# GpSimd instead of VectorE adds up the sum of squares of the first input of an eight-core decoder kernel

## The chip, the cores and the metric

The kernel runs on all 8 cores of one Trainium2 chip. The metric is the device time in microseconds (us) of the slowest core. The kernel before took 1511.28 us, the median of 3 runs (1509.68 to 1513.49). The cores share nothing during the run: each computes its own set of tokens from its own copy of the inputs, so the slowest core alone sets the time.

## The reference, cut to what matters

The reference is a small decoder of two layers (mixer, cross attention and SwiGLU in each) of width 1024. The part that this case touches is its first step, an RMS norm in front of the first projection:

```python
def rms_norm(x, g):
    xf = x.astype(jnp.float32)
    y = xf * lax.rsqrt(jnp.mean(xf * xf, axis=-1, keepdims=True) + RMS_EPS)
    return (y * g.astype(jnp.float32)).astype(x.dtype)
...
        hp = rms_norm(xp, norm_mix[l])
...
            op, cp, kp, vp = even_mixer_prompt(hp, w_in_even[e], conv_w[e], sinks[e], w_out_even[e])
```

`even_mixer_prompt` begins with `h @ w_in`, whose columns are split into gates, inputs, queries, keys and values.

## The kernel before, in words

Tokens lie along the free dimension and features on the 128 partitions. The input of a core is 1024 features, that is `CH` = 8 chunks of 128 partitions, by `COLS` = 1164 columns of tokens. A chunk comes in two tiles, `x` with 596 columns and `xr` with 568.

Every matrix product is made of three, to keep float32 accuracy: weights and activations are each split into a high and a low part, and TensorE (PE) computes `w_hi*h_hi + w_hi*h_lo + w_lo*h_hi`. ScalarE (ACT) writes `w_hi` and the activations' high parts; GpSimd (POOL) writes `w_lo` (line 786), and VectorE (DVE) the activations' low parts (helper `low`, line 1232). Weights come in units of 128x1024 (some of 128x384). SyncE (SP) loads each unit into one of three `w_raw` slots and waits for `unit_lo` before it loads a slot again.

The order of the work is a list of steps, `steps`, made ahead by `schedule()`. Each engine walks the same list and does its own share of each step, in order; semaphores join them. The first eight steps are of kind `xin`, one for each chunk `n`:

- ACT waits for the chunk's DMA, then (`slot_free`, lines 1040 to 1043) from chunk 2 on for `lo_ready` of chunk n-2, because the squares go into two slots of `sqx`. It writes the squares of `x` and `xr` (lines 1108, 1109), then `h_hi` and `hr_hi` (line 1016 is the helper `copy`), and raises `hi_ready`. After the last chunk it makes `w_hi` of weight unit 1, and then that of unit 2.
- DVE (`finish`, line 1234 on) waits for `hi_ready`, then adds the squares to `ssum0` (`add_square`: a copy at line 1226 for chunk 0, an add at line 1229 for the other seven), then writes `h_lo` and `hr_lo` (line 1232) and raises `lo_ready`.
- PE makes the first product, the keys `k0`, chunk by chunk (`linear_by_chunk`, line 851): 12 matmuls for each chunk, each time it sees `lo_ready` of the chunk.

Behind it in the list stands the step `norm` with the name `mix0`: PE waits for `lo_ready` of the last chunk and multiplies `ssum0` by a matrix of ones, in three column tiles (line 968), which sums over the partitions. DVE turns the sums to means (line 1395), ACT takes the root (line 1124), DVE the reciprocal (line 1400), and then DVE evicts the finished key tiles scaled by it (line 1368). The PSUM banks that this frees let PE begin the next product, `v0` (line 837). POOL has only its constants (line 780) and one `w_lo` for each split weight unit to do, in the order of the units.

Of the kernel before, what the change touches and what calls it, by code (L numbers as in the profile page):

```python
# [24 lines left out]
ALU = mybir.AluOpType  # L25
ACT = mybir.ActivationFunctionType
# [4 lines left out]
CH = D // P  # L31
# [20 lines left out]
SLOTS = DENSE + AW  # L52
# [4 lines left out]
COLS = SLOTS + REST  # L57
# [516 lines left out]
def program(nc, dram):  # L574
    sc = schedule()
    steps, units = sc.steps, sc.units
    with ExitStack() as ctx:
        at = places(sc)
        buf = {name: nc.alloc_sbuf_tensor_at(name, shape, dt, offset=at[name]) for name, shape, dt, _, _ in buffers(sc)}
# [5 lines left out]
        turn_bank, mix_bank = bank(TURN_BANK), bank(MIX_BANK)  # L585
        names = ("unit_hi", "unit_lo", "tile_done", "freed", "sums_read", "hi_ready", "lo_ready", "rooted", "rs_ready", "scored", "peaked",
                 "biased", "exped", "normed", "turned", "turned_in", "mixed", "mix_hi", "mixed_out", "gated",
                 "bumped", "queried", "kept", "convolved", "sample_set", "dve_chain", "consts_set", "answered")
        sem = {n: ctx.enter_context(nc.semaphore(n)) for n in names}
        gate = ctx.enter_context(nc.semaphore("past_waits"))  # L590
        landed = [ctx.enter_context(nc.semaphore(f"unit_landed{i}")) for i in range(RAW)]
# [147 lines left out]
        def sums_of(name):  # L739
            return buf[norm_sums[name]]  # L740
# [36 lines left out]
        @block.gpsimd  # L777
        def _(pool):
            for name, value in (("ones", 1.0), ("zeros", 0.0), ("no_mask", 0.0), ("qd_swa", 0.0), ("qd_dil", 0.0), ("qd_ca", 0.0)):
                pool.memset(buf[name][:], value)  # L780
            pool.memset(buf["drawn"][:], 0.0).then_inc(sem["consts_set"], 1)
            for i, n in enumerate(sc.split_units):

                pool.wait_ge(sem["unit_hi"], i + 1)
                w = P * units[n][2]
                pool.tensor_tensor(buf["w_lo"][:, i % RING, 0:w], buf["w_raw"][:, n % RAW, 0:w],  # L786
                                   buf["w_hi"][:, i % RING, 0:w].bitcast(F32), ALU.subtract).then_inc(sem["unit_lo"], 1)

        @block.tensor
        def _(pe):  # L790
# [161 lines left out]
            for s in steps:  # L952
                if s.kind == "lin":
                    linear(s)
                elif s.kind == "norm":
                    if s.name == "mix0":
                        pe.wait_ge(loads["consts"], 16 * len(CONSTS))
                        pe.wait_ge(sem["consts_set"], 1)

                    pe.wait_ge(sem["lo_ready"], s.added)  # L960

                    if s.turns:
                        pe.wait_ge(sem["turned_in"], s.turns)
                    if s.mixes:
                        pe.wait_ge(sem["mixed_out"], s.mixes)
                    sums_read(s)
                    for (a, b), n in zip(s.tiles, SUM_BANKS):
                        pe.matmul(bank(n, P, b - a), buf["ones"][:], sums_of(s.name)[:, a:b], start=True, stop=True
                                  ).then_inc(sem["tile_done"], 1)
                elif s.kind == "turn":  # L970

                    pe.wait_ge(sem["freed"], s.need)
                    if s.group:
                        tile_free(s.group)
                    else:
                        if s.t:
                            pe.wait_ge(sem["turned_in"], s.t)
                        sums_read(s)
                    out = bank(s.group.bank) if s.group else turn_bank
                    for cols, rows, c in value_turns(s):  # L980
                        mm = pe.transpose(out[0:rows, c:c + P], cols, buf["ident"][:])  # L981
                    mm.then_inc(sem["tile_done" if s.group else "turned"], 1)
                elif s.kind == "S":
                    scores(s)
                elif s.kind == "T":
                    transposes(s)
                elif s.kind == "V":
                    values(s)
                elif s.kind == "B":

                    q, keys, _ = shape_of(s.job)
                    pe.wait_ge(sem["normed"], s.job.j + 1)
                    tile_free(s.group)
                    pe.matmul(bank(s.group.bank, P, keys), buf[f"sel_{s.what}"][0:q, s.i, :], probs(s.job), start=True, stop=True
                              ).then_inc(sem["tile_done"], 1)
                elif s.kind == "pool1":

                    pe.wait_ge(sem["turned_in"], s.need)
                    pe.wait_ge(loads["pool"], 16 * 5)
                    tile_free(s.group)  # L1000
                    out, c = bank(s.group.bank, P, QUERIES), slice(P * s.g, P * s.g + P)
                    for g in range(4):
                        rows = slice(0, min(P, DENSE - P * g))
                        pe.matmul(out, buf["u_tok"][rows, g, c], buf["pool_mat"][rows, 4 * g + s.g, :], start=(g == 0), stop=False)
                    pe.matmul(out, buf["pool_past"][:, c], buf["pool_past_mat"][:, s.g, :], start=False, stop=True
                              ).then_inc(sem["tile_done"], 1)
                elif s.kind == "pool2":
                    pe.wait_ge(sem["bumped"], s.g + 1)
                    tile_free(s.group)
                    pe.matmul(bank(s.group.bank, P, QUERIES), buf["pool_w"][:, s.g, :], buf["delta"][:, s.g, :], start=True, stop=True  # L1010
                              ).then_inc(sem["tile_done"], 1)

        @block.scalar
        def _(act):
# [25 lines left out]
            def slot_free(s):  # L1040
                if s.n >= 2:

                    act.wait_ge(sem["lo_ready"], s.splits[0] - 1)
# [59 lines left out]
            for s in steps:  # L1103
                if s.kind == "xin":
                    act.wait_ge(x_landed[s.n], 32)
                    slot_free(s)
                    sq = buf["sqx"][:, s.n % 2, :]
                    act.activation(sq[:, 0:SLOTS], buf["x"][:, s.n, :], ACT.Square)
                    act.activation(sq[:, SLOTS:COLS], buf["xr"][:, s.n, :], ACT.Square)
                    copy(buf["h_hi"][:, s.n, :], buf["x"][:, s.n, :], scale=gain("mix0", s.n))  # L1110
                    copy(buf["hr_hi"][:, s.n, :], buf["xr"][:, s.n, :], scale=gain("mix0", s.n)).then_inc(sem["hi_ready"], 1)
                    if s.n == CH - 1:
# [19 lines left out]
                elif s.kind == "S":  # L1132
# [3 lines left out]
                    i, scale = job.j % SMALL, scale_of(job)  # L1136
# [61 lines left out]
        def _(dve):  # L1198
# [24 lines left out]
            def add_square(s, square, total):  # L1223

                if s.n == 0:
                    return dve.tensor_copy(total, square)

                dve.wait_ge(sem["lo_ready"], s.splits[0])
                return dve.tensor_tensor(total, square, total, ALU.add)  # L1229
# [4 lines left out]
            def finish(s):  # L1234

                sp = s.splits[0]
                dve.wait_ge(sem["hi_ready"], sp + 1)
                past_waits()
                op = None
                if s.kind == "xin":  # L1240
                    add_square(s, buf["sqx"][:, s.n % 2, :], buf["ssum0"][:, :])
                    low(buf["h_lo"][:, s.n, :], buf["x"][:, s.n, :], gain("mix0", s.n), buf["h_hi"][:, s.n, :])
                    op = low(buf["hr_lo"][:, s.n, :], buf["xr"][:, s.n, :], gain("mix0", s.n), buf["hr_hi"][:, s.n, :])
                elif s.kind == "memin":
                    add_square(s, buf["sq_mem"][:, s.n % 2, :], buf["ssum_mem"][:, :])
                    op = low(buf[f"m{s.l}_lo"][:, s.n, :], buf[f"mem{s.l}"][:, s.n, :], gain(f"mem{s.l}", s.n), buf[f"m{s.l}_hi"][:, s.n, :])
                elif s.kind == "Sout" and s.l == 0:
                    hi, lo, drawn = sample_mix(s)
                    op = dve.tensor_tensor(lo, drawn, hi.bitcast(F32), ALU.subtract)  # L1249
                elif s.evict == "residual":  # L1250
                    op = add_square(s, buf["sq_q" if s.l else "sq"][:, s.n % 2, :], buf["ssum_q" if s.l else "ssum"][:, :])
                    if s.l == 0:
                        op = low(buf["h_lo"][:, s.n, :], buf["x"][:, s.n, :], gain(s.into, s.n), buf["h_hi"][:, s.n, :])
                elif s.evict == "b0":
                    op = dve.tensor_tensor(buf["g_lo"][:, s.c, :], buf["val"][:, :], buf["g_hi"][:, s.c, :].bitcast(F32), ALU.subtract)
                elif s.evict == "up" and s.l == 0:
                    op = dve.tensor_tensor(buf["hid_lo"][:, s.i, :], buf["val"][:, :], buf["hid_hi"][:, s.i, :].bitcast(F32), ALU.subtract)
                if op is None:
                    dve.sem_inc(sem["lo_ready"], 1)
                else:  # L1260
                    op.then_inc(sem["lo_ready"], 1)
                wrote("lo_ready")
# [519 lines left out]
```

## Time and profile before

| | before |
|---|---|
| median of 3 runs | 1511.28 us |
| span of the profiled execution, slowest core (core 5) | 1535.4 us |
| spans of the eight cores | 1500.9 to 1535.4 us |
| PE busy | 1455.6 us, 95% |
| PE weight loads busy | 1373.2 us, 89% |
| DVE busy | 518.5 us, 34% |
| ACT busy | 448.9 us, 29% |
| POOL busy | 376.2 us, 25% |
| chain that ended last | PE 84%, DVE 6%, ACT 3%, DMA 3% |

The span is that of the slowest core in one execution under the profiler. The execution has no time of its own beside its span; the span is 24.1 us longer than the median of the timed runs. All rows below are of core 5. The share of an engine is a mean over the whole span; what an engine is worth in one stage is read from the timeline of that stage.

### The profile page before, as it was taken

To read this page: it belongs to the slowest core of one execution; us is meant where nothing else is said; L and a number is where in the kernel's file an instruction comes from. 1 tells how busy PE (TensorE), PEld (TensorE's weight loads), DVE (VectorE), ACT (ScalarE), POOL (GpSimd) and SP (SyncE) were. 2 spreads that over 40 slices of the span, in tenths; PEclk is the share of its full clock that TensorE was granted. 3 is DMA by queue.
4 is the path that set the end of the run, shared out by engine and by line. 5 is a ranking of instruction groups with operands and counts; after the bars stand their busy time and mean duration, and the time that the engine had idled before them with its cause. 6 is when DMAs were issued, how large, how long until landed. Compare 5 with 4: busy or idle time off the path is not lost.

```text
span 1535.4 us, 24332 instructions; the slowest of 8 cores (1500.9 to 1535.4 us)
## 1 busy us (share of the span) xinstructions
PE 1455.6 (95%) x9874; PEld 1373.2 (89%) x9874; DVE 518.5 (34%) x1371; ACT 448.9 (29%) x975; POOL 376.2 (25%) x173
## 2 busy tenths in 40 slices
PE   3899899999999999999999999999979999999997
PEld 3899787699999799999999999999968787899997
DVE  6444455625224444122211222222533423221211
ACT  6111444525323344422221222233312321221100
POOL 2122110024731127633333333334311000000000
PEclk9899986678999999999999999999989988778998
DMA  6111200022651114522222222222332134245664
GB/s 191 64 55 50 74 29 28 1 83 72 193 175 42 51 61 148 196 83 82 65 73 85 96 83 80 69 70 92 118 97 107 45 115 160 82 162 186 208 206 150
DMA packets 45873, 154.62 MB, mean 101 GB/s; under 512 B 5975, under 2 KB 9455, under 8 KB 44355
## 3 DMA queue, kind: packets, MB, share of 16 engines
q1 hardware_dynamic: 40280, 134.64, 26.6%
q10 hardware_dynamic: 5483, 18.43, 3.6%
q8 instruction: 79, 1.29, 0.3%
q14 instruction: 31, 0.25, 0.1%
HBM read 145.03 MB, written 8.05 MB: 100 GB/s over the span
## 4 chain that ended last, share of the span: by engine, by line
PE 84%; DVE 6%; ACT 3%; DMA 3%; issue 2%; POOL 0%; DVEq 0%; ACTq 0%; SPq 0%
PE psum L837 73%; PE psum L948 2%; PE psum L905 2%; DMA w_raw<-in_w 2%; PE psum L916 1%; PE psum L894 1%; PE psum L938 1%; DVE p_att L1439 1%; ACT p_att L1142 1%; PE psum L877 1%; DVE ssum L1229 1%; DVE h_lo L1232 1%; DMA vt_swa<-in_vt_swa 1%; DMA vt_dil<-in_vt_dil 1%; PE psum L981 1%
## 5 line engine op out<-in xcount | busy, mean ns | idle before, releaser
L786 POOL TENSOR_TENSOR w_lo<-w_raw,w_hi 128x1024 fp32r<-128x1024 f32 (+1 forms) x162 | 375.1, 2319 | 821.2 <-ACT w_hi L1016 821.0
L837 PE MATMUL psum<-h_hi,w_hi 128*128 128x298 f32 (+2 forms) x1296 | 396.7, 306 | 4.5 <-DVE k L1368 3.6
L837 PE MATMUL psum<-h_lo,w_hi 128*128 128x298 f32 (+2 forms) x1296 | 392.1, 303 | 0.0
L837 PE MATMUL psum<-h_hi,w_lo 128*128 128x298 f32 (+2 forms) x1296 | 391.9, 302 | 0.0
L837 PEld LDWEIGHTS psum<-h_hi,w_hi 128*128 128x128 f32 x1296 | 249.0, 192 | 7.0 <-DVE k L1368 4.3
L837 PEld LDWEIGHTS psum<-h_hi,w_lo 128*128 128x128 f32 x1296 | 249.1, 192 | 0.0
L837 PEld LDWEIGHTS psum<-h_lo,w_hi 128*128 128x128 f32 x1296 | 248.8, 192 | 0.2
L1016 ACT ACTIVATE w_hi<-w_raw 128x1024 fp32r<-128x1024 f32 (+1 forms) x162 | 161.4, 999 | 204.3 <-PE psum L837 138.8
L837 PE MATMUL psum<-hq,w_raw 128*128 128x178 f32 x896 | 156.4, 341 | 2.3 <-DVE k L1368 1.4
L837 PEld LDWEIGHTS psum<-hq,w_raw 128*128 128x128 f32 x896 | 152.9, 210 | 5.1 <-issue 2.0
L837 PE MATMUL psum<-hid_hi,w_lo 128*128 128x298 f32 x352 | 105.8, 300 | 0.0
L837 PE MATMUL psum<-hid_lo,w_hi 128*128 128x298 f32 x352 | 105.7, 300 | 0.0
L837 PE MATMUL psum<-hid_hi,w_hi 128*128 128x298 f32 x352 | 105.4, 300 | 0.0
L837 PE MATMUL psum<-g_hi,w_hi 128*128 128x298 f32 x256 | 80.2, 313 | 2.3 <-DVE g_lo L1249 1.7
L837 PE MATMUL psum<-g_hi,w_lo 128*128 128x298 f32 x256 | 80.0, 312 | 0.0
L837 PE MATMUL psum<-g_lo,w_hi 128*128 128x298 f32 x256 | 80.0, 312 | 0.0
L1343 DVE TENSOR_TENSOR x<-psum,x 128x298 f32<-128x298 f32 x64 | 29.6, 468 | 145.1 <-PE psum L837 144.4
L837 PE MATMUL psum<-m_hi,w_hi 128*128 128x256 f32 x256 | 74.2, 290 | 3.0 <-POOL w_lo L786 2.9
L837 PE MATMUL psum<-m_hi,w_lo 128*128 128x256 f32 x256 | 73.0, 285 | 0.0
L837 PE MATMUL psum<-m_lo,w_hi 128*128 128x256 f32 x256 | 72.8, 284 | 0.0
L1079 ACT ACTIVATE gate<-gate 128x298 f32<-128x298 f32 (+1 forms) x66 | 27.7, 419 | 150.7 <-DVE gate L1368 150.7
L1360 DVE TENSOR_TENSOR val<-psum,gate 128x298 f32<-128x298 f32 (+1 forms) x66 | 28.2, 427 | 126.4 <-PE psum L837 126.4
(225 smaller groups left out, 2121.2 us busy)
## 6 DMA issues: line engine op xcount, KB each, us to landing
w_raw<-in_w SPq DMA_DIRECT2D x234, 512.0 KB, 3.8
w_raw<-in_w SPq DMA_DIRECT2D x16, 192.0 KB, 2.3
w_raw<-in_w SPq DMA_DIRECT2D x8, 384.0 KB, 3.9
x<-in_x SPq DMA_DIRECT2D x8, 298.0 KB, 9.0
xr<-in_x SPq DMA_DIRECT2D x8, 284.0 KB, 9.8
mem<-in_mem ACTq DMA_DIRECT2D x2, 1024.0 KB, 5.9
out_mk<-mk ACTq DMA_DIRECT2D x2, 1024.0 KB, 6.8
out_mv<-mv ACTq DMA_DIRECT2D x2, 1024.0 KB, 5.6
```

What stands on the lines that cost most here:

```text
L786: pool.tensor_tensor(buf["w_lo"][:, i % RING, 0:w], buf["w_raw"][:, n % RAW, 0:w], buf["w_hi"][:, i % RING, 0:w].bitcast(F32), ALU.subtrac ...
L837: mm = pe.matmul(out, buf[w][:, slot, c], x[:, kk, a:b], start=(kk == 0 and i == 0), stop=(kk == s.total - 1 and i == len(terms) - 1))
L877: mm = pe.matmul(out[0:q, 0:keys], w, x, start=(i == 0), stop=(i == len(terms) - 1))
L894: mm = pe.matmul(out[0:q, 0:MEM], qc[:, (2 * job.h + c) % 4, job.a:job.a + q], mk[:, 2 * job.h + c, :], start=(c == 0), stop=(c == 1))
L905: mm = pe.matmul(out[0:q, o:o + w], mine, theirs[:, o:o + w], start=True, stop=True)
L916: mm = pe.transpose(turn_bank[0:w, c:c + q], probs(job, u)[:, o:o + w], buf["ident"][0:q, 0:q])
L938: mm = pe.matmul(mix_banks(job)[:, P * c:P * c + q], buf[f"mn{job.l}"][:, m, ch:ch + P], pt[:, P * m:P * m + q], start=(m == 0), stop=(m = ...
L948: mm = pe.matmul(mix_bank[HEAD * head:HEAD * head + HEAD, 0:q], v[0:w, HEAD * head:HEAD * head + HEAD], pt[0:w, c:c + q], start=(o == 0), ...
L1016: return act.activation(out, in_, ACT.Copy, **kw)
L1079: act.activation(g, g, ACT.Silu).then_inc(sem["gated"], 1)
L1343: op = dve.tensor_tensor(x, out, x, ALU.add)
L1360: op = dve.tensor_tensor(buf["val"][:, a:b], out, buf["gate1" if s.l else "gate"][:, s.i % 2, a:b], ALU.mult)
```

## The change

The sum of squares goes from DVE to POOL. POOL, after its first `w_lo`, waits for each chunk's squares (new semaphore `x_squared`, raised by ACT behind the second square), copies the first into `ssum0` and adds the other seven, each behind the end of the one before (new semaphore `x_summed`), and then goes on to the `w_lo` of unit 1. ACT waits for `x_summed` instead of `lo_ready` before it writes a slot of `sqx` again. PE waits for `x_summed` instead of `lo_ready` ahead of the norm `mix0`. DVE's share of `xin` is then `h_lo` and `hr_lo` alone.

```diff
+                 "x_squared", "x_summed")
@@ gpsimd
             for i, n in enumerate(sc.split_units):
-
+                if i == 1:
+                    for chunk in range(CH):
+                        pool.wait_ge(sem["x_squared"], chunk + 1)
+                        square, total = buf["sqx"][:, chunk % 2, :], buf["ssum0"][:, :]
+                        if chunk == 0:
+                            pool.tensor_copy(total, square).then_inc(sem["x_summed"], 1)
+                        else:
+                            pool.wait_ge(sem["x_summed"], chunk)
+                            pool.tensor_tensor(total, square, total, ALU.add).then_inc(sem["x_summed"], 1)
                 pool.wait_ge(sem["unit_hi"], i + 1)
@@ tensor
-                    pe.wait_ge(sem["lo_ready"], s.added)
+                    if s.name == "mix0":
+                        pe.wait_ge(sem["x_summed"], CH)
+                    else:
+                        pe.wait_ge(sem["lo_ready"], s.added)
@@ scalar
                     act.wait_ge(x_landed[s.n], 32)
-                    slot_free(s)
+                    if s.n >= 2:
+                        act.wait_ge(sem["x_summed"], s.n - 1)
...
-                    act.activation(sq[:, SLOTS:COLS], buf["xr"][:, s.n, :], ACT.Square)
+                    act.activation(sq[:, SLOTS:COLS], buf["xr"][:, s.n, :], ACT.Square).then_inc(sem["x_squared"], 1)
@@ vector
                 if s.kind == "xin":
-                    add_square(s, buf["sqx"][:, s.n % 2, :], buf["ssum0"][:, :])
```

## Rows read from the trace of the kernel before

**Rows 1.** The page: each engine's busy time, its share, its instructions.

```profile
PE 1455.6 (95%) x9874; PEld 1373.2 (89%) x9874; DVE 518.5 (34%) x1371; ACT 448.9 (29%) x975; POOL 376.2 (25%) x173
```

**Rows 2.** Chain that ended last, in order of time (start, us, what), first stage.

```profile
14.72 1.37 DVE ssum L1229
16.09 0.75 DVE h_lo L1232
16.84 0.73 DVE hr_lo L1232
17.60 0.05 DVEq L1208
17.65 0.09 issue
17.74 1.37 DVE ssum L1229
...
34.19 2.84 DVE h_lo L1232
37.03 2.82 DVE hr_lo L1232
39.85 0.04 issue
39.89 3.28 PE psum L851 x12
43.17 3.41 PE psum L968 x6
...
50.21 25.61 PE psum L837 x168
```

**Rows 3.** Timeline of DVE (start, us, instruction, idle before): chunk 6, chunk 7, the norm.

```profile
31.09 0.83 DVE L1232 SCALAR_TENSOR_TENSOR h_lo<-x,gains,h_hi 128x596 fp32r<-128x596 f32 x1
...
32.82 1.37 DVE L1229 TENSOR_TENSOR ssum<-sqx,ssum 128x1164 f32<-128x1164 f32 x1 [0.18 <-DVE hr_lo L1232]
34.11 2.92 DVE L1232 SCALAR_TENSOR_TENSOR h_lo<-x,gains,h_hi 128x596 fp32r<-128x596 f32 x1
36.96 2.88 DVE L1232 SCALAR_TENSOR_TENSOR hr_lo<-xr,gains,hr_hi 128x568 fp32r<-128x568 f32 x1
...
47.09 2.57 DVE L1400 RECIPROCAL rs<-rs 128x388 f32<-128x388 f32 x1
```

**Rows 4.** Timeline of POOL: first weight unit, then units 1 and 2 back to back.

```profile
9.55 2.35 POOL L786 TENSOR_TENSOR w_lo<-w_raw,w_hi 128x1024 fp32r<-128x1024 f32 x1 [7.91 <-ACT w_hi L1016]
33.36 5.87 POOL L786 TENSOR_TENSOR w_lo<-w_raw,w_hi 128x1024 fp32r<-128x1024 f32 x2 [21.46 <-ACT w_hi L1016]
```

**Rows 5.** Tile `w_lo`: POOL's durations (ns, min/median/max) up to 60 us, then whole span.

```profile
L786 POOL TENSOR_TENSOR w_lo<-w_raw,w_hi x4: 2347/2610/3035, 9.6 to 48.8; 128x1024 fp32r<-128x1024 f32 x4
```

```profile
L786 POOL TENSOR_TENSOR w_lo<-w_raw,w_hi x162: 1002/2394/3035, 9.6 to 1195.6; 128x1024 fp32r<-128x1024 f32 x146, 128x384 fp32r<-128x384 f32 x16
```

**Rows 6.** Timeline: squares of chunks 0 and 1, DVE's copy, ACT's two weight copies.

```profile
9.38 0.68 ACT L1108 ACTIVATE sqx<-x 128x596 f32<-128x596 f32 x1
...
11.88 0.68 ACT L1108 ACTIVATE sqx<-x 128x596 f32<-128x596 f32 x1
...
12.10 0.77 DVE L1226 COPY ssum<-sqx 128x1164 f32<-128x1164 f32 x1 [12.10 <-ACT hr_hi L1016]
...
32.24 2.00 ACT L1016 ACTIVATE w_hi<-w_raw 128x1024 fp32r<-128x1024 f32 x2
```

**Rows 7.** Timeline of POOL: two fills.

```profile
0.74 0.20 POOL L780 MEMSET ones<- 128x128 f32 x1 [0.29 <-POOLq L1744]
...
1.13 0.30 POOL L780 MEMSET no_mask<- 128x256 f32 x1
```

**Rows 8.** Windows (stretch, length, busy us and instructions by engine, PE clock, DMA share, GB/s).

```profile
14.00:18.00 4.00, 3.52 (x13) 3.32 (x14) 3.44 (x5) 3.39 (x6) 0.00 (x0) 1.00 0.95 305
18.00:34.00 16.00, 10.75 (x69) 9.60 (x69) 15.12 (x16) 14.38 (x22) 0.64 (x1) 1.00 0.51 162
34.00:40.00 6.00, 0.69 (x6) 0.46 (x4) 5.84 (x3) 1.52 (x2) 5.23 (x2) 0.93 0.25 87
40.00:47.00 7.00, 6.57 (x18) 4.65 (x18) 1.52 (x3) 1.05 (x2) 0.00 (x0) 0.57 0.22 77
50.00:56.00 6.00, 5.79 (x23) 5.79 (x24) 5.93 (x5) 0.00 (x0) 1.10 (x1) 0.50 0.25 87
56.00:62.00 6.00, 6.00 (x46) 6.00 (x45) 1.41 (x4) 0.00 (x0) 0.00 (x0) 0.98 0.00 1
```

**Rows 9.** Timeline of PE: first and last of the 12 matmuls of chunk 5.

```profile
29.68 0.41 PE L851 MATMUL psum<-h_hi,w_hi 128*128 128x298 f32 x1 [1.14 <-DVE hr_lo L1232]
...
31.26 0.29 PE L851 MATMUL psum<-hr_hi,w_lo 128*128 128x284 f32 x1
```

More of the change, by code:

```diff
@@ L587, in program @@
                  "biased", "exped", "normed", "turned", "turned_in", "mixed", "mix_hi", "mixed_out", "gated",
-                 "bumped", "queried", "kept", "convolved", "sample_set", "dve_chain", "consts_set", "answered")
+                 "bumped", "queried", "kept", "convolved", "sample_set", "dve_chain", "consts_set", "answered",
+                 "x_squared", "x_summed")
         sem = {n: ctx.enter_context(nc.semaphore(n)) for n in names}
```

## The prediction, made before the changed kernel ran

> **What bounds the kernel now.** I read the page's busy times first: PE is busy 95% of the span, so whatever delays PE at one place is added to the end, and work off PE is free unless PE waits for it [rows 1]. The change touches only the first 50 us, so I then read the chain that ended last for that stretch. From 14.7 us on it runs through DVE, chunk after chunk: one add of squares (1.37 us), `h_lo` (0.75), `hr_lo` (0.73) and some 0.15 of waiting, one chunk every 3.02 us [rows 2]. PE's 12 matmuls of a chunk lie in the shadow of that: it is busy 10.75 of 16 us [rows 8]. So in this stage DVE is late, not PE, and taking the 1.37 us add away looks like a gain of 7 x 1.37 + 0.77 = 10.4 us at first sight.
>
> The next view is DVE's timeline of the last chunk. `h_lo` takes 0.83 us in chunk 6 and 2.92 in chunk 7, and `hr_lo` 2.88 [rows 3]. Nothing differs but that POOL runs two `w_lo` at this time, 33.36 to 39.23 [rows 4]. POOL suffers as well: 3.035 us for one of them against 2.347 alone [rows 5]. The starts fit together to a strict alternation. POOL's first `w_lo` is issued at 33.36 while DVE's add still runs to about 34.15; then POOL works and DVE's `h_lo`, begun at 34.11, ends only at 37.03, one normal length after POOL's first ends near 36.3; then POOL's second, then `hr_lo`. So a DVE instruction with two SBUF inputs and a POOL subtraction exclude one another, and where both are waiting they take turns, one each. A turn pair (one DVE instruction, one `w_lo` of 1024 columns) takes 36.96 - 34.11 = 2.85 us [rows 3].
>
> **The change part by part.** (1) Removed from DVE: one copy and seven adds, 10.4 us as above, all of it on the chain of this stage.
>
> (2) Added to POOL: seven adds of 1164 columns. The trace has no POOL add of this width, only the same kind of instruction at 1024 columns (2347 ns) and at 384 (1002 ns, the least of all) [rows 5]. The slope is (2347 - 1002) / 640 = 2.10 ns for a column, so an add takes 2347 + 140 x 2.10 = 2.64 us alone, and a turn pair with one DVE instruction 2.85 + 0.29 = 3.15 us.
>
> (3) Added to POOL: a copy of 1164 columns, which the trace doesn't show. It lies between a fill, 0.20 us for 128 columns and 0.30 for 256 [rows 7], so 0.1 + 1164 x 0.0008 = 1.0 us at this width, and the two-input 2.64. I take 1.8, the middle. The bounds move the end by -0.8 to +0.8 us.
>
> (4) What alternates now. DVE has 16 instructions left in the stage, `h_lo` and `hr_lo` of eight chunks, all with two SBUF inputs. POOL has the copy, seven adds and then at once the `w_lo` of units 1 and 2. POOL's first `w_lo` ends at 11.90 [rows 4]; the copy ends near 13.7, and DVE's first `h_lo`, ready at 12.1 [rows 6], has waited for it. From there every turn pair brings one add and one DVE instruction: the seventh add ends at 13.7 + 7 x 3.15 = 35.7. ACT doesn't slow this: its work on a chunk is 11.88 - 9.38 = 2.5 us [rows 6], less than a pair, and it waits for a sum two chunks back only. By then DVE has made 7 instructions, and the eighth ends at 36.5: four chunks. `w_hi` of units 1 and 2 is made about 2 us ahead of that (ACT's last chunk starts behind the fifth add, 13.7 + 15.8 = 29.5, and needs 2.5 and two weight copies of 1 us [rows 6]), so both `w_lo` take their turns too, and DVE's ninth and tenth end at 39.3 and 42.2. Six are left without a rival, 6 x 0.75 and three waits of 0.1: DVE is done at 46.9. Before, it was at 39.85 [rows 2]. The DVE lost 10.4 us of work and ends 7.0 us later, because before the change 14 of its 16 low parts ran beside an idle POOL, and now 10 of 16 wait for one.
>
> The Trainium skill, SBUF — State Buffer, section "Who interferes with whom", says that VectorE and GpSimd share a port pair under an exclusive lock held for a whole instruction, and that a VectorE instruction with two SBUF inputs contends with a GpSimd one that reads SBUF. The trace agrees with its 2.92 against 0.83 us. By that rule the copy of (3) blocks DVE as the adds do.
>
> (5) PE. The chunks reach PE at about 17, 24, 30, 36.5, 42.2, 43.8, 45.3 and 46.9. PE's clock was 0.50 of full, its lower level of 1.2 GHz, when work came after a pause: the 12 matmuls at 39.89, after 5.3 us of idleness, took 3.28 us, and those of `v0` from 50.2 to 56 ran so, while at full clock the 12 of chunk 5 took 31.26 + 0.29 - 29.68 = 1.87 from start to end, and a steady stream 6.00 / 46 = 0.13 for each [rows 2, 8, 9]. So the chunk at 42.2 starts slow. After 4 to 6 us of steady work (as in 14.5 to 18.5 and 50.2 to 56) it speeds up, with 16 to 24 matmuls done; the other 24 to 32 at 0.13 us take 3.1 to 4.2. The keys end at about 50.4 to 51.3, against 43.17: +7.2 to +8.1. The norm's matmuls then run at 2.4 GHz, half of their 3.41 us, which gives back 1.7. The sums themselves have been ready since 35.7 and hold nothing up.
>
> (6) The tail of the norm (DVE means, ACT root, reciprocal, eviction, until `v0` at 50.21) is unchanged and starts +5.5 to +6.4 us later. `v0` starts either slow as before, or, if the pause of 3.6 us no longer takes the clock down, at full speed, which gives back half of its 5.8 slow us. No row has a pause of that length behind full clock; 5.3 us (34.6 to 39.9) was enough to lose it, and the pauses of 3.02 - 1.87 = 1.15 between chunks weren't [rows 8]. I take slow, and a third of the chance for the other.
>
> (7) Queues. `w_lo` of units 1 and 2 end at about 38.6 and 41.4 instead of 36.4 and 39.2; both are needed by PE only at `v0` and later, so this is hidden by the norm, and would cost only if `v0` started before 41.4. SP's loads of units 4 and 5 wait for them, 2.2 us later, with units 2 and 3 of PE work in front: hidden. ACT's new wait replaces one that came later in the cycle, so nothing queues behind it. The two semaphores cost nothing that a row shows.
>
> Sum against the profiled execution: 1535.4 + 6.0 = 1541.4, with +6.0 the middle of (6). The median of the runs is 24 us under this span; the stage is short and looks the same whatever the rest does, so I add the same +6.0: 1517.3 us, its own range 1516.3 to 1518.8 with the bounds of the copy.
>
> **The rivals.** A: two turns for DVE. POOL's next add has to wait for its own end through a semaphore, which `w_lo` never does. If it asks later than DVE's 0.75 us instruction lasts, DVE runs both of a chunk's before the next add. Then a chunk takes 2.41 + 1.5 = 3.95 us, the last low part is done at 13.7 + 1.5 + 7 x 3.95 = 42.9, +3.0, the two `w_lo` come behind it, and PE has 2.3 us pauses: if it stays at full clock it saves 1.4 on the last chunk and 1.7 on the norm, which cancels the 3.0. 0 to +3, say 1513. Against it: DVE's own wait of this kind costs about 0.15 us [rows 2], well below 0.75.
>
> B, the other side: POOL's adds don't block DVE, as would be if the exclusion came from what `w_lo` reads or writes and not from two-input instructions as such. Then POOL makes a chunk in 2.64 + 0.2, the fifth add ends at 27.9, ACT's last chunk is ready at 30.6, DVE's at 32.2, the keys at 34.0, and the norm's reciprocal starts near 36.5 instead of 47.1: -10.6, about 1500.7. It decides from the first add on. Only the untouched form of the add speaks for it; both are two-input float32 instructions of the same engine.
>
> C: as forecast, but `v0` starts at full clock: +3.1, 1514.4.
>
> D: PE never speeds up before the norm ends: four chunks of 3.28 from 42.2, then 3.41, end at 58.7 less 46.6: +12, 1523.
>
> That the change doesn't do what it says is not possible by the diff: DVE's adds are gone.
>
> **How the numbers follow.** Chances: forecast 0.45, C 0.20, A 0.20, B 0.07, D 0.08. 0.3% is 4.5 us, about what a measurement can tell from no change. Forecast and D are slower, 0.53; to this I add 0.02 of C's upper end: 0.55. A and the rest of C are the same, 0.38. B is faster, 0.07. The range leaves out B, and D's upper part: 1510.5 (A's lower end) to 1521.
>
> **What would show it.** In the changed kernel's timeline: POOL adds of 2.6 us alone but about 3.2 apart; `h_lo` and `hr_lo` near 2.9 to 3.2 us in ten of 16 instances; the last `hr_lo` at 47; PE's keys ending at 51 on full clock; the reciprocal near 53. Wrong if pairs of low parts of 0.8 us stand between the adds (A), or all low parts take 0.8 (B), or if the clock windows of `v0` differ (C, D).

## The result and the profile after

The changed kernel is slower by about half a percent: 1521.01 us (median of 12 runs) against 1512.87 us of the kernel before (12 runs, made beside them), ratio 1.005 with a 95% interval of 1.003 to 1.007, which is +4.5 to +10.6 us with +7.6 in the middle. The forecast was +6.0 us, a ratio of 1.004. In some executions a part of the cores is granted a lower clock and the time is longer: three such runs (1596.19 to 1675.29 us) are in the median of 1521.01 and not in the ratio (without them the median is 1518.84 us, +6.0), and the profile in front (core 5, mean granted clock 0.932, span 1535.4 us) was taken at a lower clock than the one below (core 2, 0.960, 1515.6 us), so neither the two spans nor the forecast's 1541.4 us can be compared. A second comparison, made later side by side on one chip, gave 1.004 (1.0003 to 1.0077).

The page of the changed kernel (slowest core, span 1515.6 us) has the same number of PE instructions, eight instructions less on DVE and eight more on POOL. The DVE's busy time has still gone up, by 7.2 us, although 10.4 us of adds left it [rows 1]:

```profile
PE 1429.4 (94%) x9874; PEld 1346.4 (89%) x9874; DVE 525.7 (35%) x1363; ACT 448.8 (30%) x975; POOL 398.3 (26%) x181
```

A low part that waits for POOL is counted as busy while it waits. The timeline of DVE in the changed kernel (start, us, instruction) shows which ones; these answer to [rows 3]:

```profile
12.99 1.52 DVE L1245 SCALAR_TENSOR_TENSOR h_lo<-x,gains,h_hi 128x596 fp32r<-128x596 f32 x1 [12.99 <-ACT hr_hi L1028]
14.43 3.19 DVE L1245 SCALAR_TENSOR_TENSOR hr_lo<-xr,gains,hr_hi 128x568 fp32r<-128x568 f32 x1
17.80 3.03 DVE L1245 SCALAR_TENSOR_TENSOR h_lo<-x,gains,h_hi 128x596 fp32r<-128x596 f32 x1 [0.17 <-DVE hr_lo L1245]
...
33.38 3.18 DVE L1245 SCALAR_TENSOR_TENSOR hr_lo<-xr,gains,hr_hi 128x568 fp32r<-128x568 f32 x1
36.74 2.69 DVE L1245 SCALAR_TENSOR_TENSOR h_lo<-x,gains,h_hi 128x596 fp32r<-128x596 f32 x1 [0.18 <-DVE hr_lo L1245]
39.35 2.88 DVE L1245 SCALAR_TENSOR_TENSOR hr_lo<-xr,gains,hr_hi 128x568 fp32r<-128x568 f32 x1
42.41 0.84 DVE L1245 SCALAR_TENSOR_TENSOR h_lo<-x,gains,h_hi 128x596 fp32r<-128x596 f32 x1 [0.18 <-DVE hr_lo L1245]
...
46.64 0.80 DVE L1245 SCALAR_TENSOR_TENSOR hr_lo<-xr,gains,hr_hi 128x568 fp32r<-128x568 f32 x1
53.02 2.57 DVE L1412 RECIPROCAL rs<-rs 128x388 f32<-128x388 f32 x1
```

The first low part waits for POOL's copy (1.52 us), the next seven for one add each (3.02 to 3.19), the ninth and tenth for one `w_lo` each (2.69 and 2.88), and the last six for nobody (0.8). The timeline of POOL has the other side of each turn; it answers to [rows 4]:

```profile
10.43 2.34 POOL L795 TENSOR_TENSOR w_lo<-w_raw,w_hi 128x1024 fp32r<-128x1024 f32 x1 [8.78 <-ACT w_hi L1028]
12.72 1.15 POOL L789 COPY ssum<-sqx 128x1164 f32<-128x1164 f32 x1
14.09 21.87 POOL L792 TENSOR_TENSOR ssum<-sqx,ssum 128x1164 f32<-128x1164 f32 x7 [0.21 <-ACT sqx L1122]
35.92 5.71 POOL L795 TENSOR_TENSOR w_lo<-w_raw,w_hi 128x1024 fp32r<-128x1024 f32 x2
```

The seven adds take (35.92 - 14.09) / 7 = 3.12 us each, one turn pair. The chain that ended last (start, us, what) shows what this does to PE; it answers to [rows 2]:

```profile
36.74 0.09 DVE h_lo L1245
36.83 2.52 issue
39.35 2.89 DVE hr_lo L1245
42.24 0.04 issue
42.29 8.26 PE psum L860 x48
50.54 0.67 PE psum L980 x2
...
53.02 2.58 DVE rs L1412
55.59 0.02 issue
55.62 0.48 DVE k L1380
56.10 0.04 issue
56.14 13.87 PE psum L846 x90
```

The input arrives at slightly different times in each execution: ACT's first `w_hi` starts between 7.2 and 9.3 us on the cores of the two profiles. So I measure the stage from that instruction on, on each core, and take the mean of the eight cores. The table has two marks: the end of the last low part, and the first matmul of `v0`.

| kernel | last low part, us from first `w_hi` | `v0`, us, mean of 8 cores | change of `v0` | ratio to before, 95% interval |
|---|---|---|---|---|
| before | 31.4 | 41.1 | | |
| changed | 38.1 | 47.1 | +6.0 | 1.005 (1.003 to 1.007) |
| changed, `w_lo` late | 34.2 | 43.3 | +2.3 | 1.0013 (0.9991 to 1.0035) |
| halved adds | 34.8 | 43.2 | +2.1 | 1.000 (0.9976 to 1.0024) |
| halved adds, `w_lo` late | 32.8 | 40.4 | -0.7 | 0.9995 (0.9981 to 1.001) |
| before, `w_lo` late | 27.2 | 34.8 | -6.3 | 0.996 (0.9932 to 0.9987) |
| no adds | 25.1 | 33.8 | -7.3 | 0.9958 (0.993 to 0.9985) |
| fills for adds | 25.0 (22.9 on core 1) | 33.3 | -7.8 | 0.994 (0.9915 to 0.9965) |
| no adds, `w_lo` late | 22.9 | 30.5 | -10.6 | 0.9921 (0.9898 to 0.9945) |

The order of the ratios is that of the `v0` column, and their size agrees with it within the intervals (1 us is 0.066%): what the stage gains or loses reaches the end.

### The profile page after: what moved, and what is told of

It is laid out like the page before. It is cut to its first block, busy times and chain, and to the rows that moved or that the text cites. A ratio compares the mean times of both kernels' runs of the same rounds, so it can differ in the third digit from the quotient of the medians.

```text
span 1515.6 us, 24339 instructions; the slowest of 8 cores (1509.2 to 1515.6 us)
## 1 busy us (share of the span) xinstructions
PE 1429.4 (94%) x9874; PEld 1346.4 (89%) x9874; DVE 525.7 (35%) x1363; ACT 448.8 (30%) x975; POOL 398.3 (26%) x181
## 4 chain that ended last, share of the span: by engine, by line
PE 83%; DVE 6%; DMA 4%; ACT 3%; issue 3%; POOL 1%; DVEq 0%; ACTq 0%; SPq 0%
PE psum L846 71%; DMA w_raw<-in_w 3%; PE psum L957 2%; PE psum L914 2%; PE psum L925 2%; PE psum L947 1%; PE psum L903 1%; DVE hr_lo L1245 1%; DVE p_att L1451 1%; ACT p_att L1155 1%; PE psum L1006 1%; DMA vt_swa<-in_vt_swa 1%; PE psum L886 1%; POOL w_lo L795 1%; PE psum L993 1%
## 5 line engine op out<-in xcount | busy, mean ns | idle before, releaser
L846 PE MATMUL psum<-hq,w_raw 128*128 128x178 f32 x896 | 141.7, 318 | 3.0 <-DMA w_raw<-in_w 1.5
L846 PEld LDWEIGHTS psum<-hq,w_raw 128*128 128x128 f32 x896 | 137.1, 191 | 7.0 <-issue 2.7
```

The costliest lines, as they stand in the source:

```text
L846: mm = pe.matmul(out, buf[w][:, slot, c], x[:, kk, a:b], start=(kk == 0 and i == 0), stop=(kk == s.total - 1 and i == len(terms) - 1))
```

## The experiments

**The kernel before, with `w_lo` of unit 1 held back.** The exclusion was read from one place of the trace of before, the last chunk. This run takes POOL away from that place and leaves all else as it was.

```diff
             for i, n in enumerate(sc.split_units):
+                if i == 1:
+                    pool.wait_ge(sem["lo_ready"], CH)
                 pool.wait_ge(sem["unit_hi"], i + 1)
```

> The kernel before (DVE adds the squares), with one wait more: POOL starts w_lo of unit 1 only when all eight chunks' low parts are written (lo_ready 8). Theory (a POOL instruction that reads SBUF and a DVE one with two SBUF inputs take turns): h_lo and hr_lo of chunk 7 take 0.83 and 0.80 us instead of 2.92 and 2.88, the last low part ends 4.1 us earlier, PE meets its last chunk after a pause of 1.15 us at full clock (1.4 us less), the norm's matmuls take 1.7 us less: v0 starts about 7 us earlier, ratio 0.995. Rival (chunk 7 is slow for another reason, such as ACT's table load at 34.25 us): both stay near 2.9 us and the ratio is 1.000 or above, since w_lo now comes 2 to 3 us later.

Measured: ratio 0.996 (0.9932 to 0.9987). The timeline of DVE in this run, last chunk and first reciprocal:

```profile
33.47 0.83 DVE L1234 SCALAR_TENSOR_TENSOR h_lo<-x,gains,h_hi 128x596 fp32r<-128x596 f32 x1
34.22 0.80 DVE L1234 SCALAR_TENSOR_TENSOR hr_lo<-xr,gains,hr_hi 128x568 fp32r<-128x568 f32 x1
39.45 2.57 DVE L1402 RECIPROCAL rs<-rs 128x388 f32<-128x388 f32 x1
```

and its chain:

```profile
35.08 1.90 PE psum L853 x12
36.98 0.67 PE psum L970 x2
```

Both low parts are short, and PE takes the last chunk in 1.90 us instead of 3.28 [rows 2]. ACT's table load still stands beside them (33.62 us), so it isn't the cause. One wait more on POOL makes this kernel faster than both of the case.

The same trace shows a DVE instruction that a `w_lo` does not hold up, one with a single SBUF input (timelines of DVE and of POOL, then the same instruction in the kernel before with POOL idle):

```profile
42.43 2.57 DVE L1402 RECIPROCAL rs<-rs 128x388 f32<-128x388 f32 x1
```

```profile
41.11 2.34 POOL L788 TENSOR_TENSOR w_lo<-w_raw,w_hi 128x1024 fp32r<-128x1024 f32 x1 [1.32 <-ACT w_hi L1018]
```

```profile
53.06 2.57 DVE L1400 RECIPROCAL rs<-rs 128x388 f32<-128x388 f32 x1
```

They overlap by 1.0 us, and both have the length that they have alone (2.57, and 2.35 in [rows 4]). So POOL does not exclude every instruction of DVE.

**The changed kernel with the same wait.** The edit is the same, in front of `pool.wait_ge(sem["unit_hi"], i + 1)`, behind the adds.

> The changed kernel (POOL adds the squares) with the same wait of POOL on lo_ready 8 ahead of w_lo of unit 1. Theory: only the copy and the seven adds block low parts; the ninth and tenth low part take 0.83 us instead of 2.69 and 2.88, the last ends some 4 us earlier than in the changed kernel, PE's keys end some 3.6 us earlier: +1.4 us against before, ratio 1.001 (the changed kernel: 1.005). Rival (the loss of the changed kernel lies elsewhere, in the waits or in PE's clock): ratio stays near 1.005.

Measured: 1.0013 (0.9991 to 1.0035); `v0` +2.3 us against before instead of +6.0. The ninth low part is short now, the eighth, beside the last add, isn't (timeline of DVE):

```profile
32.25 3.18 DVE L1247 SCALAR_TENSOR_TENSOR hr_lo<-xr,gains,hr_hi 128x568 fp32r<-128x568 f32 x1
35.61 0.84 DVE L1247 SCALAR_TENSOR_TENSOR h_lo<-x,gains,h_hi 128x596 fp32r<-128x596 f32 x1 [0.18 <-DVE hr_lo L1247]
```

In both kernels of the case two low parts meet the two `w_lo`, so the wait helps both: it takes 3.8 us off `v0` in the changed kernel (47.1 to 43.3) and 6.3 in the kernel before (41.1 to 34.8), where the last low part ends 4.2 us earlier and PE also takes the last chunk and the norm faster. With `w_lo` out of the way on both sides, the copy and the adds on POOL cost 43.3 - 34.8 = 8.5 us, though they took 10.4 us off DVE. The changed kernel's +6.0 us are these 8.5 less the 2.5 by which the meeting with `w_lo` costs it less than it cost the kernel before.

**No adds at all.** What would the move have given if POOL's adds had cost DVE nothing? The kernel before, with the seven adds left out:

```diff
-                    add_square(s, buf["sqx"][:, s.n % 2, :], buf["ssum0"][:, :])
+                    if s.n == 0:
+                        add_square(s, buf["sqx"][:, 0, :], buf["ssum0"][:, :])
```

> The kernel before without the seven adds of squares on DVE (only chunk 0's squares are copied, so the sum of squares of chunks 1 to 7 is left out); POOL does nothing new. It prices what moving the sum would have given if POOL's adds had blocked nobody. Theory: ACT's 2.5 us for a chunk is then the bound, the last low part ends near 31 us instead of 39.8, v0 starts some 11 us earlier, ratio 0.993. Rival (the stage is bound by the input's DMA or PE, and the sum was hidden anyway): chunks stay near 3 us, ratio 0.998 to 1.000.

Measured: 0.9958 (0.993 to 0.9985), `v0` -7.3 us: faster, but short of the 11 us expected. The miss is mine, and of the same kind as the effect that I was testing. DVE, early now, meets `w_lo` all the same (timelines of DVE and of POOL, slowest core):

```profile
29.38 0.84 DVE L1232 SCALAR_TENSOR_TENSOR h_lo<-x,gains,h_hi 128x596 fp32r<-128x596 f32 x1 [0.94 <-ACT hr_hi L1016]
30.13 2.97 DVE L1232 SCALAR_TENSOR_TENSOR hr_lo<-xr,gains,hr_hi 128x568 fp32r<-128x568 f32 x1
```

```profile
30.16 5.18 POOL L786 TENSOR_TENSOR w_lo<-w_raw,w_hi 128x1024 fp32r<-128x1024 f32 x2 [18.67 <-ACT w_hi L1016]
```

and on this core PE, kept waiting by it, then took its last chunk and the norm at its lower level, 1.2 GHz (chain, then the window's clock of 0.50). On cores 1, 2 and 4 `v0` comes at 32.7 us, on this one at 35.5:

```profile
33.16 3.28 PE psum L851 x12
36.44 3.40 PE psum L968 x6
```

```profile
35.00:39.00 4.00, 4.00 (x12) 2.76 (x11) 0.56 (x1) 0.52 (x1) 0.34 (x1) 0.50 0.62 216
```

**No adds, and `w_lo` late.** Both edits together, to see whether these two things were all that was missing.

> The run without the seven adds of squares (left out of the sum), and POOL waits for lo_ready 8 ahead of w_lo of unit 1. Theory: the run without adds stayed short of its 11 us because its last low part (2.97 us) took turns with w_lo and PE then met its last chunk at half clock. Without that the last low part ends at 25.1 - 2.2 = 22.9 us from the first w_hi, PE takes the last chunk and the norm at full clock, v0 starts at 30.3 us (before 41.4, without adds 33.7), ratio 0.9925. Rival (PE or ACT bounds the stage by then): v0 not before 33 us, ratio 0.996 as without adds.

Measured: 0.9921 (0.9898 to 0.9945); last low part at 22.9 us, `v0` at 30.5. The forecasts were 22.9, 30.3 and 0.9925. That closes the account: a sum of squares that blocks nobody is worth 11 to 12 us here, together with the wait that holds `w_lo` back. Of the 10.6 us at `v0` the wait alone gives 6.3. Without the adds the chunks then come every 2.5 us, ACT's pace [rows 6], instead of every 3.02 [rows 2], so 9.6 us of adds off DVE are worth 4.3 more.

**Fills in place of the adds.** Is it any POOL instruction that excludes DVE's, or one that reads SBUF? The changed kernel, with 2.1 us of constant fills in the place of each add:

```diff
-                            pool.tensor_tensor(total, square, total, ALU.add).then_inc(sem["x_summed"], 1)
+                            pool.memset(buf["rs"][:, :], 1.0)
+                            pool.memset(total, 1.0).then_inc(sem["x_summed"], 1)
```

> The changed kernel, but POOL writes two constant fills of 1164 columns (about 1 us each) in place of each of the seven adds; the sum of squares of chunks 1 to 7 is left out. The Trainium skill, SBUF - State Buffer, section Who interferes with whom, says that a VectorE instruction with two SBUF inputs contends with a GpSimd one that reads SBUF, not with one that only writes. By that rule the low parts beside the fills take 0.83 us, only the first one (beside the copy) and those beside w_lo are long, and the ratio is near that of the run without adds, 0.993. Rival (any POOL instruction takes turns with DVE): low parts of 1.5 us or more beside each fill, a chunk takes 2 x (0.95 + 0.7) = 3.3 us, ratio 1.000 to 1.004.

Measured: 0.994 (0.9915 to 0.9965). POOL's fills and DVE's low parts of chunks 0 and 1 overlap without a trace of each other (timelines of DVE and of POOL):

```profile
14.16 0.80 DVE L1246 SCALAR_TENSOR_TENSOR hr_lo<-xr,gains,hr_hi 128x568 fp32r<-128x568 f32 x1
15.32 0.84 DVE L1246 SCALAR_TENSOR_TENSOR h_lo<-x,gains,h_hi 128x596 fp32r<-128x596 f32 x1 [0.37 <-ACT hr_hi L1029]
16.08 0.81 DVE L1246 SCALAR_TENSOR_TENSOR hr_lo<-xr,gains,hr_hi 128x568 fp32r<-128x568 f32 x1
```

```profile
13.79 1.07 POOL L792 MEMSET rs<- 128x1164 f32 x1 [0.19 <-ACT sqx L1123]
14.79 1.07 POOL L793 MEMSET ssum<- 128x1164 f32 x1
16.29 1.07 POOL L792 MEMSET rs<- 128x1164 f32 x1 [0.43 <-ACT sqx L1123]
```

All semaphores and waits of the change are in this kernel, and its chunks come every 2.5 us. So the new waits cost nothing, and what excludes is POOL's reading. The Trainium skill, SBUF — State Buffer, section "Who interferes with whom", says just this of a GpSimd instruction that only writes; the 0.84 and 0.81 us agree with it.

**Halved adds.** If the turns go by instruction, shorter POOL instructions must cost DVE less for each turn:

```diff
-                            pool.tensor_tensor(total, square, total, ALU.add).then_inc(sem["x_summed"], 1)
+                            pool.tensor_tensor(total[:, 0:SLOTS], square[:, 0:SLOTS], total[:, 0:SLOTS], ALU.add)
+                            pool.tensor_tensor(total[:, SLOTS:COLS], square[:, SLOTS:COLS], total[:, SLOTS:COLS], ALU.add
+                                               ).then_inc(sem["x_summed"], 1)
```

> The changed kernel with each of POOL's seven adds cut in two instructions, of 596 and of 568 columns. Theory (turns go by instruction, one each): a turn pair is 0.73 + 1.2 = 1.95 us, low parts take some 2.0 us instead of 3.0 to 3.2, a chunk's two low parts are done every 3.9 us instead of 6.3; 14 low parts are done when the adds are, the last two take turns with the w_lo of units 1 and 2 at 2.7 to 2.9 us. From ACT's first w_hi to the end of the last low part: about 37.6 us (before 31.4, changed 38.1), but PE has its chunks spread evenly; to v0 43 to 45 us (before 41.4, changed 47.2). Ratio 1.001 to 1.003. Rival (POOL keeps the ports for both halves, or turns go by time): low parts stay at 3.0 to 3.2 us, ratio 1.005.

Measured: 1.000 (0.9976 to 1.0024), `v0` +2.1 us. Low parts take 1.73 and 2.0 us (timeline of DVE, chunk 3):

```profile
23.63 1.73 DVE L1247 SCALAR_TENSOR_TENSOR h_lo<-x,gains,h_hi 128x596 fp32r<-128x596 f32 x1 [0.17 <-DVE hr_lo L1247]
25.27 2.00 DVE L1247 SCALAR_TENSOR_TENSOR hr_lo<-xr,gains,hr_hi 128x568 fp32r<-128x568 f32 x1
```

Each waits for one half add, also in mid-stream. The last low part ended at 34.8 us and not at the 37.6 that I had expected: DVE kept step with POOL and only the sixteenth low part met a `w_lo`, not the last two.

**Halved adds, and `w_lo` late.**

> As the run with halved adds, and POOL waits for lo_ready 8 ahead of w_lo of unit 1. Theory: the last two low parts take 0.8 us; from ACT's first w_hi to the end of the last low part about 33.4 us (late_after 34.2, before 31.4), to v0 37 to 40 us, ratio 0.997 to 1.000: the best that POOL's sum gives, and still behind late_before (34.8 us to v0). Rival (with short turns POOL's sum costs nothing and DVE is relieved): last low part by 28 us, v0 by 35, ratio 0.995 or less.

Measured: 0.9995 (0.9981 to 1.001), `v0` -0.7 us. The best arrangement tried with the sum on POOL equals the kernel before and stays 5.6 us behind the kernel before with that wait (34.8).

**Both once more.** The two whole kernels again on another occasion, and the faster one a third time:

> The changed kernel unaltered, side by side with late_before_again on one chip. Theory: 1.005 (interval 1.003 to 1.007 in its first runs), v0 46.8 to 47.8 us behind the first w_hi. Rival (the first 12 runs hid a difference between chips): 1.002 or less.

Measured: 1.004 (1.0003 to 1.0077), `v0` at 46.6 to 48.0 us.

> The kernel before with w_lo of unit 1 held back until lo_ready 8, a second time. Theory: 0.996, faster than both kernels, v0 34.8 us behind the first w_hi. Rival (the first result was the chip's): 0.999 to 1.001.

Measured: 0.9984 (0.9937 to 1.0032), `v0` at 34.8 on every core. The chip's times scattered too widely to say more, so:

> The kernel before with w_lo of unit 1 held back until lo_ready 8, a third time, since its second comparison (0.9984, interval 0.9937 to 1.0032) left faster and no change open. Theory: 0.996, v0 34.8 us behind the first w_hi. Rival (the 6 to 7 us gained in the first stage are given back later): v0 at 34.8 us all the same, but ratio 0.999 to 1.001.

Measured: 0.9941 (0.9907 to 0.9975), `v0` at 34.8. Of the three comparisons two lie wholly below 1, and none contradicts 0.996.

## Why the prediction was right, and where it was off

The direction, the mechanism and the place held, and the size nearly: +6.0 us forecast, +7.6 measured, with the interval around it from +4.5 to +10.6. Point by point:

- (1) and (2), the adds: a turn pair was forecast at 3.15 us and is 3.12; the take-turns rule, read from two low parts and two `w_lo` in [rows 3, 4], held for all of the changed kernel's ten.
- (3), the copy, was mis-sized. I took 1.8 us, the middle of 1.0 and 2.64; it took 1.15, near the fill. That is 0.65 us in the sum of the stage.
- (4), DVE: ten long low parts and six short ones were forecast, and ten and six came. The last ended at 38.1 us from the first `w_hi`; the forecast was 46.9 - 8.42 = 38.5. The copy's 0.65 us less is in there, and DVE's waits at the turns of the chunks took back a part.
- (5), PE: the keys were to end at 50.4 to 51.3 in a profile whose first `w_hi` starts at 8.42, thus at 42.0 to 42.9 from it. They ended at 50.54 - 9.30 = 41.2. I had PE meet the fifth chunk at the lower level; it ran the first three matmuls at full clock and then fell, and rose at 46.2, 3.9 us behind the start of the stream: the short end of my 4 to 6.
- (6), the tail: the norm's matmuls ran at full clock as forecast (0.67 us for the first two, where before six took 3.41 [rows 2]). `v0` started +6.0 us later in the mean of the cores, within the +5.5 to +6.4. That it meets the middle is in part luck: the forecast started from core 5, where `v0` comes at 50.21 - 8.42 = 41.8 us, and so put it at 47.8; it came at 47.1, early by about the copy's 0.65, and the mean of before is itself 0.7 below core 5. Whether `v0` starts slow was the open point, rival C. It was neither case in full: PE fell to 1.2 GHz at 56.7 and rose again near 59.9 on this core, 3.2 us of slow matmuls instead of the 5.8 of [rows 8]. The first hundred matmuls of `v0` take 14.9 us on all eight cores of the changed kernel, and on two of before, but 15.8 to 16.1 on its other six. So a part of rival C came true: a hundred matmuls into `v0`, the mean of the cores is +5.3 us and no longer +6.0.
- (7), the queues: POOL's `w_lo` of units 1 and 2 ended at 41.6, and `v0` didn't wait for them.

Of the rivals, A (two turns for DVE to each add) fell: its pairs of 0.8 us never stand between adds. It would have needed POOL to ask more than 0.75 us late. B (POOL's adds block nobody) fell too, but the fills show what it would have looked like, and the runs without adds put its price at 7.3 us in this arrangement. I had said 10.6, and had overlooked that `w_lo` meets the last low part also then. That step failed outright; it stood in a rival and not in the forecast. D (PE slow until the norm's end) fell by PE's rise at 46.2. Two sums of the working are off by little: a chunk in A is 2.41 + 1.5 = 3.91 us and not 3.95, and the forecast's own range with the bounds of the copy is 1516.0 to 1518.5 us and not 1516.3 to 1518.8.

What stays open: the ratio's +7.6 us is 1.6 more than the +6.0 of the stage. The stage's +5.3 to +6.0 lie within the interval, the medians given with the result are 6.0 apart, and the second comparison gave 1.004, so I don't read a second cause into it; none was tried for.

## What to carry to other kernels

Before work is moved to an engine that looks idle, look in the trace for the places where the two engines do work at the same time, and compare the same instruction there with its normal length: two low parts of 2.9 us among fourteen of 0.8 told which way the result would go. Between VectorE with two SBUF inputs and a GpSimd instruction that reads SBUF time isn't shared but added, so moving an add there relieved nothing here and raised its price from 1.37 us on DVE to some 2.4 of exclusion (an estimate: the 3.12 of a turn pair less DVE's own 0.75). Look instead for GpSimd work that has time and let it wait until the chain has passed: that one wait was worth 6.3 us to `v0`, and the best form of the move tried, with the same wait, 0.7.

## What the runs showed of the hardware that I had not expected

The column of the granted clock and the pace of the matmuls can disagree early in a run. In the changed kernel the clock reads 1.00 for the window from 18 to 34 us, but the 36 matmuls in it were busy for 9.58 us, 0.27 each, where before 69 took 10.75, 0.16 each [rows 8]:

```profile
18.00:34.00 16.00, 9.58 (x36) 8.55 (x36) 15.65 (x6) 14.38 (x22) 15.28 (x6) 1.00 0.53 176
```

The timeline of PE has them 0.25 us apart, the pace of the lower level (23 in 5.79 us at a clock of 0.50 [rows 8]):

```profile
24.91 0.45 PE L860 MATMUL psum<-h_hi,w_hi 128*128 128x298 f32 x1
25.16 0.45 PE L860 MATMUL psum<-h_lo,w_hi 128*128 128x298 f32 x1
25.41 0.45 PE L860 MATMUL psum<-h_hi,w_lo 128*128 128x298 f32 x1
```

Why the column reads 1.00 there stays open. So for a short stage I would read the clock from the distance of the matmuls' starts. And fourteen POOL instructions of half the size took less from this stage than seven whole ones: with turns by instruction, the length of the other engine's instruction is what a blocked engine pays (1.73 and 2.0 us for a low part instead of 3.02 to 3.19).
